# Down projection of a two-layer decoder step as seven block products per two weight units, in place of eight

**Profiler page.** One profiled execution on the slowest core, in us unless ns is written; L12 is line 12 of the kernel. 1 busy time (PEld: TensorE's weight loads), 2 busy tenths in 40 slices (PEclk: granted clock), 3 DMA queues, 4 the chain that ended last, 5 costly groups with the idle time before them and its releaser, 6 DMA issues.

```text
span 2669.9 us, 51802 instructions
## 1 busy us (share of the span) xinstructions
PE 2552.2 (96%) x21408; PEld 2421.9 (91%) x21408; DVE 1167.0 (44%) x1907; ACT 1211.1 (45%) x1746; POOL 736.5 (28%) x563
## 2 busy tenths in 40 slices
PE   7989999999999999999999799999999998999997
PEld 6967899998999999999989579899999998999997
DVE  3443677776411631021253536777774126310213
ACT  3252676776533252132242526767765324422322
POOL 4312111111111354333353031111111124433331
PEclk9989999999999999999999899999999999999999
DMA  4234577766777223222222255676777762322221
GB/s 142 80 123 172 143 190 186 194 173 182 177 173 160 82 72 87 88 88 89 82 89 80 107 215 131 180 197 177 190 192 173 161 148 64 95 87 87 87 88 66
DMA packets 87521, 353.43 MB, mean 132 GB/s; under 512 B 10800, under 2 KB 10864, under 8 KB 80928
## 3 DMA queue, kind: packets, MB, share of 16 engines
q0 software_dynamic: 36064, 167.93, 25.7%
q1 hardware_dynamic: 51264, 182.74, 21.9%
HBM read 321.55 MB, written 29.07 MB: 131 GB/s over the span
## 4 chain that ended last, share of the span: by engine, by line
PE 77%; DVE 8%; ACT 5%; DMA 4%; issue 4%; DVEq 1%; ACTq 1%; POOL 1%; SPq 0%; POOLq 0%
PE acc L443 21%; PE acc L444 21%; PE acc L446 21%; DVE region L1503 2%; DMA out_stout<-region 2%; PE px L775 1%; DVE region L1615 1%; DVE region L1621 1%; PE acc L873 1%; PE acc L490 1%; DMA wring_parts<-in_wst 1%; PE px L787 1%; PE px L715 1%; PE px L637 1%; PE px L675 1%
## 5 line engine op out<-in xcount | busy, mean ns | idle before, releaser
L443 PE MATMUL acc<-xhi,whi 128*128 128x272 f32 x3552 | 988.8, 296 | 13.0 <-DMA wring_parts<-in_wst 9.4
L444 PE MATMUL acc<-xlo,whi 128*128 128x272 f32 x3552 | 959.9, 289 | 0.0
L446 PE MATMUL acc<-xhi,wring_parts 128*128 128x272 f32 x3552 | 737.4, 289 | 0.0
L924 ACT ACTIVATE whi<-wring 128x1024 fp32r<-128x1024 f32 x340 | 358.9, 1056 | 782.2 <-DMA wring<-in_wst 741.4
L443 PEld LDWEIGHTS acc<-xhi,whi 128*128 128x128 f32 x3552 | 670.3, 189 | 36.8 <-issue 32.4
L1762 POOL TENSOR_TENSOR wring_parts<-wring,whi 128x1024 fp32r<-128x1024 f32 x198 | 478.8, 2420 | 717.0 <-ACT whi L924 703.8
L444 PEld LDWEIGHTS acc<-xlo,whi 128*128 128x128 f32 x3552 | 670.1, 189 | 2.6
L446 PEld LDWEIGHTS acc<-xhi,wring_parts 128*128 128x128 f32 x3552 | 556.8, 188 | 0.0
L443 PE MATMUL acc<-region_parts,whi 128*128 128x272 f32 x1792 | 483.2, 289 | 0.0
L444 PE MATMUL acc<-big_parts,whi 128*128 128x272 f32 x1536 | 413.0, 288 | 0.0
L446 PE MATMUL acc<-region_parts,wring_parts 128*128 128x272 f32 x1792 | 370.7, 288 | 0.0
(11 more groups left out here) (236 smaller groups left out, 2782.5 us busy)
## 6 DMA issues: line engine op xcount, KB each, us to landing
wring<-in_wst SPq DMA_DIRECT2D x340, 512.0 KB, 3.6
wring_parts<-in_wst POOLq DMA_DIRECT2D x142, 512.0 KB, 6.6
region<-scratch_ac POOLq DMA_DIRECT2D x16, 1088.0 KB, 8.5
region<-in_st POOLq DMA_DIRECT2D x16, 1024.0 KB, 6.9
out_stout<-region POOLq DMA_DIRECT2D x16, 1024.0 KB, 7.6
big<-in_kc POOLq DMA_DIRECT2D x16, 768.0 KB, 6.5
big<-in_vc POOLq DMA_DIRECT2D x16, 768.0 KB, 8.1
out_kv<-region POOLq DMA_DIRECT2D x2, 3264.0 KB, 9.8
```

The source lines that it names most:

```text
L443: nc.tensor.matmul(o, w_hi_, hi, start=first, stop=False)
L444: nc.tensor.matmul(o, w_hi_, lo, start=False, stop=False)
L446: mm = nc.tensor.matmul(out[:, 512 * h:512 * h + HT], w_lo_, parts(h)[0], start=False, stop=last)
L924: hi = nc.scalar.activation(whi[:, slot, :], whole[:, slot, :], ACT.Copy)
```

**Old kernel.**

- median of 3 runs: 2664.35 us (2663.1 to 2665.82)
- span of the profiled execution: 2669.9 us
- TensorE matmul busy: 2552.2 us (96%), 21408 matmuls
- ScalarE / VectorE / GpSimd busy: 1211.1 (45%) / 1167.0 (44%) / 736.5 us (28%)
- TensorE share of the chain that ended last: 77%

**Computes.**

```python
# D_MODEL 1024, D_FF 4096, float32
x = layer_norm(DEEPNORM_ALPHA * x + mix, ln1_g, ln1_b)
hid = jnp.square(jax.nn.relu(jnp.einsum('bld,df->blf', x, w_up)))
x = layer_norm(DEEPNORM_ALPHA * x + jnp.einsum('blf,fd->bld', hid, w_down), ln2_g, ln2_b)
```

**Patch.** Two down units (two output tiles, 1024 of the 4096 hidden features) become a "quad". Its weight is cut into 2 x 2 blocks of 512 x 128, the hidden tiles into 2 x 2 blocks by features and token halves, and the four output blocks come from seven block products (84 matmuls) in place of eight (96). VectorE forms three sums of weight blocks per quad and a fourth on them, ScalarE rounds all seven blocks, and GpSimd forms their remainders. The four differences of hidden tiles (`turns`) are formed while the up products run. A layer now has four rounds, each of eight up units (four pairs) and four quads; there are 16 quads a layer. The up products themselves stay as they were. The four PSUM half banks Z, X, W, Y of the quads are those of the two accumulators.

```diff
-                for f in range(2):
-                    ...
+                for q in range(4):
+                    for k in range(8 * q, 8 * q + 8):
+                        if k == 8 * q and q > 0:
+                            pe.wait_ge(q_dve, took(L, 4 * q - 1, BANK_LAST["Y"]))
+                        if k > 1:
                             gemm(L, T_FFN, 0, k, [unit(L, U_FFN + k)], x_parts)
+                    first_quad(L, 4 * q)
+                    for n in range(4 * q + 1, 4 * q + 4):
+                        quad(L, n, 2 * L + 1 if n == QUADS - 2 else None)
                 layer_norm(2 * L + 1)
...
+            def product(n, p, out, kks=range(4), start=True):
+                for kk in kks:
+                    w_h, w_l = block_of(n, p, kk)
+                    hi, lo = h_operand(p, kk)
+                    nc.tensor.matmul(out, w_h, hi, start=start and kk == 0, stop=False,
+                                     skip_group_check=not start)
+                    nc.tensor.matmul(out, w_h, lo, start=False, stop=False, skip_group_check=not start)
+                    mm = nc.tensor.matmul(out, w_l, hi, start=False, stop=kk == 3, skip_group_check=not start)
...
+            def first_quad(L, n):
+                early = ((1, "Z"), (6, "X"), (4, "W"), (5, "Y"))
+                pe.wait_ge(hid_split, 32 * L + 2 * (n + 2) + 2)
+                for p, name in early:
+                    need_block(L, n, p)
+                    bank_taken(L, n - 1, name)
+                    product(n, p, bank[name], range(3))
+                for i, (p, name) in enumerate(early):
+                    pe.wait_ge(hid_split, 32 * L + 2 * (n + 3) + (1 if i == 0 else 2))
+                    product(n, p, bank[name], (3,)).then_inc(q_done, 1)
+                late_products(L, n)
...
# ScalarE: per pair of up units i, corners, turns_high and, for the first two pairs of a round, quad_high
+            def corners(L, i):
+                outs = ((h_raw[:, 0, :], b12), (h_raw[:, 2, :], h_raw[:, 1, :]))
+                for k in range(2):
+                    u = U_FFN + 2 * i + k
+                    if u + AHEAD < UNITS:
+                        high(L, u + AHEAD)
+                    unit_done(unit(L, u))
+                    if k == 0 and i > 0:
+                        act.wait_ge(hid_split, 32 * L + 2 * i - 1)
+                    nc.scalar.activation(outs[k][0], acc[k][:, 0:HT], ACT.Relu)
+                    nc.scalar.activation(outs[k][1], acc[k][:, 512:512 + HT], ACT.Relu).then_inc(acc_free[k], 1)
+                act.drain()
+                nc.scalar.activation(b12, b12, ACT.Square)
+                nc.scalar.activation(h_raw, h_raw, ACT.Square)
+                act.drain()
+                nc.scalar.activation(h_hi[i % 4], h_raw, ACT.Copy).then_inc(hid_hi, 1)
+            def turns_high(L, i):
+                act.wait_ge(hid_turned, 16 * L + i + 1)
+                nc.scalar.activation(t_hi[i % 4], t_raw[i % 4], ACT.Copy).then_inc(hid_thi, 1)
+            def quad_high(L, n):
+                ...
+                nc.scalar.activation(q_hi[n % 2][:, 0, :], q_raw[n % 2][:, 0, :], ACT.Copy).then_inc(q_high, 1)
+                act.wait_ge(q_summed, 2 * g + 1)
+                nc.scalar.activation(q_hi[n % 2][:, 1:4, :], q_raw[n % 2][:, 1:4, :], ACT.Copy).then_inc(q_high, 1)
+                act.wait_ge(q_summed, 2 * g + 2)
+                nc.scalar.activation(q_hi[n % 2][:, 4:7, :], q_raw[n % 2][:, 4:7, :], ACT.Copy).then_inc(q_high, 1)
...
# VectorE
+            def pair_slot(L, i):
+                turns(L, i)
+                hidden_low(L, i)
+                turns_low(L, i)
+                if i % 4 < 2:
+                    sums_one(L, i)
+                    sums_two(L, i)
...
# GpSimd
+            def quad_low(L, n):
+                ...
+                pool.wait_ge(q_summed, 2 * g + 2)
+                pool.wait_ge(q_high, 3 * g + 1)
+                tensor(0, 1)
+                pool.wait_ge(q_high, 3 * g + 2)
+                tensor(1, 2)
+                pool.wait_ge(q_high, 3 * g + 3)
+                tensor(4, 5)
+                tensor(2, 4)
+                tensor(5, 7)
...
+                for q in range(4):
+                    for i in range(4 * q, 4 * q + 4):
+                        for k in range(2):
+                            u = U_FFN + 2 * i + k + AHEAD
+                            if u < UNITS:
+                                low(L, u)
+                        if i % 4 < 2:
+                            quad_low(L, i)
+                    quad_low(L, 4 * q + 2)
+                    quad_low(L, 4 * q + 3)
```

More of the change, by code:

```diff
@@ L15 @@
+from collections import namedtuple
 from contextlib import ExitStack
@@ L119, in unit_of, with first_of, product_done, took @@
     return (slot, use, 16 * (L * len(same) + same.index(u) + 1)) if u in ADDED else (slot, use)
+Scratch = namedtuple("Scratch", "lsq sumsq sumd xsum mean var rstd shift")
+BLOCK = {1: 0, 5: 1, 2: 2, 4: 3, 6: 4, 7: 5, 3: 6}
+OPERAND = {1: ("r", 0), 2: ("r", 2), 3: ("r", 1), 4: ("t", 3), 5: ("t", 0), 6: ("t", 2), 7: ("t", 1)}
+ORDER_FIRST, ORDER = (1, 6, 4, 5, 7, 2, 3), (1, 6, 5, 7, 4, 2, 3)
+LOW_NEED = {1: 1, 5: 2, 6: 3, 4: 4, 2: 4, 7: 5, 3: 5}
+TAKES = 8
+BANK_LAST = {"Z": 7, "X": 5, "W": 6, "Y": 8}
+def first_of(n):
+    return n % 4 == 0
+def product_done(L, n, p):
+    return 7 * (QUADS * L + n) + (ORDER_FIRST if first_of(n) else ORDER).index(p) + 1
+def took(L, n, k):
+    return TAKES * (QUADS * L + n) + k
+def use_of(L, n):
+    return (QUADS * L + n) // 2
 def build(nc, A):
@@ L283, in build, with scratch @@
         hdec = reg.take(256)
-        reg.restart(after_stores)
-        hhi = reg.take(FT, T, split=True)
         reg.restart(after_merged)
         part = reg.take(KT, T)
[L288 to L294, removed]
+        def scratch(of):
+            return Scratch(of(2 * T, 0).rearrange("p (a b) -> p a b", a=2), of(T, 1), of(T, 0), of(T, 1),
+                           *(of(QT, 1) for _ in range(4)))
@@ new lines, in build, with in_ring, both @@
+        reg.restart()
+        spot = [0, 0]
+        def in_ring(n, side):
+            spot[side] += n
+            return (whi_raw if side == 0 else whole)[:, 2:4, :].rearrange("p s n -> p (s n)")[:, spot[side] - n:spot[side]]
+        norm = [scratch(lambda n, side: reg.take(n)), scratch(in_ring)]
+        assert reg.at <= after_stores
+        def both(region, at, n):
+            return tuple(v[:, at:at + n * HT].rearrange("p (a b) -> p a b", a=n) for v in (region.t, region.split))
+        h_hi, h_lo, t_raw, t_hi, t_lo = [], [], [], [], []
@@ new lines, in build @@
+        at_a, at_b = 7168 + 14 * HT, after_merged + 30 * HT
+        assert at_a + 7 * HT <= after_merged and at_b + 10 * HT <= REG
+        places = [(at, at + 3 * HT, at + 6 * HT, at + 10 * HT) for at in (7168, after_merged + 16 * HT)]
+        places.append((at_a, at_b, at_b + 3 * HT, at_a + 3 * HT))
+        for r_hi, r_lo, u_hi, u_lo in places:
+            h_hi.append(both(reg, r_hi, 3)[1])
+            h_lo.append(both(reg, r_lo, 3)[1])
+            t_hi.append(both(reg, u_hi, 4)[1])
+            t_raw.append(both(reg, u_lo, 4)[0])
+            t_lo.append(both(reg, u_lo, 4)[1])
@@ new lines, in build, with blocks @@
+        h_hi.append(both(reg, at_b + 7 * HT, 3)[1])
+        h_lo.append(aux_parts[:, 0:3 * HT].rearrange("p (a b) -> p a b", a=3))
+        t_hi.append(oT_parts[:, :, :].rearrange("p a (b n) -> p (a b) n", b=2))
+        t_raw.append(both(big, 7168, 4)[0])
+        t_lo.append(both(big, 7168, 4)[1])
+        b12 = big.t[:, 7168 + 4 * HT:7168 + 5 * HT]
+        def blocks(v):
+            return v.rearrange("p (b n) -> p b n", b=7)
+        q_raw = [blocks(r.t[:, 0:3584]) for r in (big, reg)]
+        q_lo = [blocks(r.split[:, 0:3584]) for r in (big, reg)]
@@ L297, in build @@
+        q_hi = [blocks(r.split[:, 3584:7168]) for r in (big, reg)]
         acc = [ctx.enter_context(nc.psum_tensor(f"acc{i}", [P, 1024], F32)) for i in range(2)]
@@ L354, in build @@
         wab_ld, gate_th, mrg_done = sem("wab_ld"), sem("gate_th"), sem("mrg_done")
-        relu_done, hid_ready, part_done = sem("relu_done"), sem("hid_ready"), sem("part_done")
+        q_loaded, q_loaded12 = ([sem(f"{n}{b}") for b in range(2)] for n in ("q_loaded", "q_loaded12"))
+        q_summed, q_high, q_low, q_done, q_dve = (sem(n) for n in ("q_summed", "q_high", "q_low", "q_done", "q_dve"))
+        hid_hi, hid_turned, hid_thi, hid_split = (sem(n) for n in ("hid_hi", "hid_turned", "hid_thi", "hid_split"))
         ln_x, ln_sum, ln_rough, ln_c, ln_d, ln_sq, ln_added, ln_dsum, ln_qsum = (
@@ L397, in load, with load_quad @@
                 sp.wait_ge(w_used[slot], use + 1)
-                sp.dma_start(whole[:, slot, :], A["wst"][bass.ds(L * UNITS + u + SLOTS * rounds, 1)].rearrange(
+                sp.dma_start(whole[:, slot, :], A["wst"][bass.ds(L * STORED + u + SLOTS * rounds, 1)].rearrange(
                     "u p n -> (u p) n")).then_inc(w_loaded[slot], 16)
```

(231 more changed lines are left out.)

166 lines of the change are left out of this document (85 added, 81 removed).

**Effect.** Slower: a run takes 2.5% more time than it did.

The changed kernel takes 2735.02 us (median of 5 runs, 2725.6 to 2742.32) against 2664.1 us: a ratio of 1.0252, 95% interval 1.023 to 1.0274, so slower. The profiled execution after took 2728.92 us, with a span of 2726.8 us.

A forecast was written before the change was run, and what follows sets the result against it. TensorE alone was taken to bound the feed-forward part; -48 (matmuls removed) + 48 (up pairs) + 21 (first quads) + 3 (return to up products) = +24 us, so about 2688 us, slower, with a range of 2640 to 2725 us.

The forecast's parts named there:

- The 48 us saved: Feed-forward quads: 12 matmuls fewer in each of 32 quads, 384 x 0.125 us = 48 us less on TensorE.
- 48 in the up pairs: First two up pairs of each of eight rounds: late preparation delays TensorE some 3 us a pair, 48 us in all.
- 21 at the first quad of a round: A round's first quad covers 4.5 us of the 7.1 us chain to its hidden blocks: 2.6 x 8 = 21 us.
- 3 at the return to the up products: Going back to the up products, TensorE waits for the last VectorE addition, about 0.5 us six times: 3 us.
- forecast 13.4: First two pairs of a round: accumulator reading ends 13.4 us after the pair's last product; TensorE wanted it at 12.
- forecast 21: GpSimd's quad remainders (8.4 us, from 10.1) push the up unit's remainder due at 18 to about 21 us.
- 3 us a pair: Lateness of the up products in two pairs of each of eight rounds, some 3 us each.
- In the other quads every engine fits: Quads after a round's first, 10.5 us each: every engine's work fits, so the sum has no term for them.
- one rate for VectorE: VectorE's added work was scaled by columns at 1.42 ns a column.
- The way to the other side: Three weight units held ahead and two accumulators absorb the pairs' lateness; only 24 us of handoffs paid: 2640 us; faster 0.30.

**Why the prediction was right in direction and wrong in size.**

The forecast was 2688 us, slower by 24; the change made the kernel slower by 71, to 2735, outside the range of 2640 to 2725.

- **The main cause of the outcome.** In the first two up pairs of each round the preparation of the quads' weights stands in order ahead of what the next up products need. VectorE forms the weight sums behind the hidden differences; ScalarE waits for them, rounds the quad, and only then reads the accumulator that TensorE wants next; GpSimd forms the quad's remainders ahead of the next up units'. With the sums first and the remainders spread over four pairs, and not one operation less, the kernel took 2679.0 us in place of 2735.0. These 56 us are the price of the order: by the distances of matmul starts in the two traces TensorE stood 45.6 us less and lost 12.3 us less at half pace. Either move alone won less: 24 us with the sums first, nothing with the remainders spread.
- **The 48 us saved.** 384 fewer matmuls at 0.125 us: true. With the distances of matmul starts in the trace the balance of the two feed-forward parts closes with it to about 1 us.
- **The standing of TensorE.** The sum had 72 us: 48 in the up pairs, 21 at the first quad of a round, 3 at the return to the up products. The view of waits has 76.8 us: 54.0 at the up products, with the return (3.2), and 22.8 in the quads. The terms came out near: 50.8 us in the pairs for 48, 16.5 at the first quads for 21, 3.2 at the return for 3. In the first pair of a round the forecast times hold: the accumulator was read 13.1 us after the pair's last product (forecast 13.4), and GpSimd's remainder was ready at 21.1 (forecast 21). In the second pair the accumulator was read only 18.0 us after it, so that 40.1 of the 50.8 us are waits for ScalarE and 10.7 for GpSimd, where the forecast had GpSimd's remainder as the later of the two. That its 3 us a pair came out near all the same is in part luck. "In the other quads every engine fits" left out 6.3 us: 2.2 to 2.3 us in the second to last quad of each layer, where VectorE also works for the layer norm, and 0.3 to 0.4 us in the third quad of the other rounds. By the distances of matmul starts all standing of the two parts grew by 86.6 us; of what goes beyond the 76.8, about 8 us lie in the time from a signal to the first matmul and 2 around the layer norms.
- **The step that failed: the sum priced a wait of TensorE at its own length.** After the longer waits the granted clock fell to 0.50 and matmuls started 0.226 us apart in place of 0.1255. This cost 34.1 us in the two parts, against 5.4 before: 29 us that the sum had no term for. They are the largest part of the 47 us by which the forecast was too low; the growth of standing beyond the 72 us of the sum is another 15. With six idles of 3.4 us put into the kernel before, the clock fell to 0.50 behind each, and the time grew by 29 us where the idles are 20.6 us (3.44 each from matmul start to matmul start). The kernel before showed it too: in the stretch with the layer norm its clock was 0.94 (length, busy time and instructions of TensorE, its weight loads, VectorE, ScalarE and GpSimd, then clock and DMA).

```profile
930.00:990.00 60.00, 53.73 (x412) 53.14 (x412) 25.29 (x32) 32.19 (x42) 33.02 (x17) 0.94 0.21 64
```

Of the clock's two levels 0.50 is the lower, 1.2 GHz, and 1.00 the upper, 2.4 GHz. The Trainium skill, "TensorE: Matmul & The Clock Gate", "What's actually happening", says that the gate's level follows how busy TensorE has been recently; the kernel with the six idles agrees, with 0.50 behind an idle and 1.00 with dense products.
- **VectorE's rate beside GpSimd.** The sum took one rate for VectorE, 1.42 ns a column. It was right, or a little high, where GpSimd was idle. An addition of 512 columns with both inputs in SBUF took 0.68 us alone and 2.88 us while GpSimd formed two remainders; a subtraction of 1088 columns 1.29 and 2.27. A subtraction with one input in PSUM took 1.00 us either way. So ScalarE waited 5.25 us for the sums of the second pair and 2.1 us for those of the first, which is most of why the second accumulator was read so late. The Trainium skill, "GPSIMD Engine Reference", "Specifications", states that GpSimd shares its SBUF interfaces with VectorE and that VectorE instructions with two SBUF inputs contend; these figures agree.
- **The way to the other side** was that units held ahead and two accumulators would absorb the pairs' lateness, for 2640 us. They did not: without that lateness, in the reordered kernel, TensorE's standing fell by 45.6 us. Even that kernel is 0.44% slower than the one before (interval 0.27% to 0.61%): against it, standing is 41.0 us longer (22.8 us are waits in the quads, 16.6 of them at the first ones, and 9.6 are waits for accumulators) and half pace 16.4 us, which is more than the 48 us saved. The waits at the first quads were not taken away in any run, so what is left without them is open.

**What to carry to other kernels.**

Where one engine is at its limit and the change takes work from it by giving work to three others, read each of the others in its own order: ask what stands in its queue ahead of the instruction that releases the busy engine's next buffer. Price a wait of about 3 us of a dense TensorE above its length (here 29 us for 20.6 us of idle); behind its shorter waits, up to 1.9 us from start to start, the changed kernel had a stretch at half pace only once. Price a VectorE operation by its inputs and by what GpSimd does at that moment. When removing one wait wins nothing, look whether the next wait has grown in its place before you dismiss it; here two moves together won 56 us, and alone 24 and none.

**What the hardware showed that I had not expected.**

- The clock fell a little after the end of a wait as well as at it: behind the first of the six idles five matmuls still started 0.125 us apart, and only then, about 0.8 us after the idle's end, 0.23 apart for 3.4 us.
- With two SBUF inputs VectorE was up to four times as slow beside GpSimd (0.68 to 2.88 us), and GpSimd itself was slower: two up remainders took 5.78 us where one alone takes 2.40; its five portions for a quad took 10.86 us beside VectorE's sums and 8.41 with VectorE idle for most of that time.
